# A float32 expert stage with the tokens as stationary operand in place of a split one with the weights as stationary operand

### What is the reference?

```python
def _expert_choice_ffn(h, w_router, w_gate, w_up, w_down):
    B, L, D = h.shape
    cap = EXPERT_CAPACITY_FACTOR * L // N_EXPERTS
    aff = jax.nn.softmax(jnp.einsum('bld,de->ble', h, w_router).astype(jnp.float32), axis=-1)
    gates, idx = lax.top_k(jnp.swapaxes(aff, 1, 2), cap)
    xg = jax.vmap(lambda hb, ib: hb[ib])(h, idx)
    a = jax.nn.silu(jnp.einsum('becd,edf->becf', xg, w_gate)) * jnp.einsum('becd,edf->becf', xg, w_up)
    y = jnp.einsum('becf,efd->becd', a, w_down) * gates[..., None].astype(h.dtype)
    return jax.vmap(lambda ib, yb: jnp.zeros((L, D), yb.dtype).at[ib.reshape(-1)].add(yb.reshape(-1, D)))(idx, y)
...
        h = h + _expert_choice_ffn(_rms(h, ln2_g[l]), w_router[l], w_gate[l], w_up[l], w_down[l])
```

### What does the change do?

The splitting goes away: weights and tokens are multiplied as plain float32. The tokens become the stationary operand (128 of them, `xT[:, k, :]`) and 512 columns of the weights stream past, straight from the slot the DMA filled. There are nine slots of 2 MB, again 12 chunks an expert. The two left-over tokens, padded with zeros to 32, are a stationary operand of 32 columns; their products for four different stretches of 512 weight columns go to the partitions 0, 32, 64 and 96 of one PSUM bank, one after another in the program. For gate and up they are issued once per half of the gated width, after four chunks, and in the down product after each chunk. silu and the product with `up` leave rows of tokens (`a_main`, `a_rest`), which TensorE transposes for the down product; the result comes out in rows of tokens and isn't transposed. The expert loop is unrolled.

The diff, where runs of more than three removed lines (all in the functions shown above), semaphore names and unchanged waits are left out:

```diff
...
 PADW = 8
 LP = L + 2 * PADW
 ROUNDS = -(-CAP // 8)
-SLOT = 8 * 512
+SLOT = 4 * 1024
 FT = FF // P
...
+RING = 9
+HALF, HN = FF // 2, 512
+CH = 12
+Q = 32
+A_BANK, B_BANK, R_BANK, T_BANK = 0, 2, 4, 6
+XT_USES, USES = 3, 9
 SMALL = 204160
...
+        w_slot = [at(f"w_slot{i}", i * 4 * SLOT, [4, 1024]) for i in range(RING)]
+        place = [RING * 4 * SLOT]
+        def next_at(name, shape):
             here = place[0]
...
+            place[0] += -(-int(np.prod(shape)) * 4 // 32) * 32
+            return at(name, here, shape)
+        xg, xgx, y_sb, yx_sb, y_odd = (next_at(n, [D]) for n in ("xg", "xgx", "y", "yx", "y_odd"))
+        xT, xT_rest = next_at("xT", [KD, P]), next_at("xT_rest", [KD, Q])
+        a_main = [next_at(f"a_main{h}", [HALF]) for h in (0, 1)]
+        a_rest = [next_at(f"a_rest{h}", [HN]) for h in (0, 1)]
+        aT, aT_rest = next_at("aT", [FT, P]), next_at("aT_rest", [FT, Q])
         assert place[0] <= SMALL
         nc_rest = [SMALL]
...
+            def load(n):
+                e, c = n // CH, n % CH
+                if c < 8:
+                    h, part, up = c // 4, (c % 4) // 2, c % 2
+                    src = (w_gate, w_up)[up][0, e, 512 * part:512 * part + 512, HALF * h:HALF * h + HALF]
+                else:
+                    src = w_down[0, e, 512 * (c - 8):512 * (c - 8) + 512, :]
+                sp.dma_start(w_slot[n % RING][:], src.rearrange("(k p) n -> p k n", p=P)).then_inc(s_w[n % RING], 16)
             sp.wait_ge(scores, 6 * NT)
-            load(0, 0)
+            load(0)
             sp.wait_ge(scores, 8 * NT)
-            load(0, 3)
+            load(3)
...
+            for n in (1, 2, 4, 5, 6, 7):
+                load(n)
+            for b in range(2):
+                sp.wait_ge(s_table[b], 16 * ((NT + 1 - b) // 2))
+                sp.wait_ge(s_sums[b], 16 * ((NT + 1 - b) // 2))
+            sp.wait_ge(h2_ready, NT)
+            load(8)
+            for n in range(RING, E * CH):
+                sp.wait_ge(chunk_done, n - RING + 1)
+                load(n)
             sp.wait_ge(s_scat, 16 * E)
             sp.wait_ge(s_scatx, 16 * E)
             sp.dma_start(out[0], sums[META:L, :]).then_inc(s_out, 16)
...
             def gather(e):
...
+                if e:
+                    pool.wait_ge(moe_tr, USES * (e - 1) + XT_USES)
+                    pool.wait_ge(s_gath, 16 * e)
+                    pool.wait_ge(s_gathx, 16 * e)
+                pool.indirect_dma_start(xg[:, :], None, table, bass.IndirectOffsetOnAxis(ap=idx[:, 0, e:e + 1], axis=0)
                                         ).then_inc(s_gath, 16)
-                pool.indirect_dma_start(xgx, None, table, bass.IndirectOffsetOnAxis(ap=gidx[0:CAPX, 1:2], axis=0)
+                pool.indirect_dma_start(xgx[0:CAPX, :], None, table,
+                                        bass.IndirectOffsetOnAxis(ap=idx[0:CAPX, 1, e:e + 1], axis=0)
                                         ).then_inc(s_gathx, 16)
...
+            def scatter(e):
+                if e:
                     pool.wait_ge(s_scat, 16 * e)
                     pool.wait_ge(s_scatx, 16 * e)
...
+                pool.wait_ge(y_taken, e + 1)
+                pool.indirect_dma_start(sums, bass.IndirectOffsetOnAxis(ap=idx[:, 0, e:e + 1], axis=0), y_sb[:, :], None,
                                         compute_op=ALU.add).then_inc(s_scat, 16)
...
+                pool.wait_ge(yx_ready, e + 1)
+                pool.indirect_dma_start(sums, bass.IndirectOffsetOnAxis(ap=idx[0:CAPX, 1, e:e + 1], axis=0),
+                                        yx_sb[0:CAPX, :], None, compute_op=ALU.add).then_inc(s_scatx, 16)
...
+            pool.memset(xgx[0:Q, :], 0.0).then_inc(rest_zero, 1)
+            pool.wait_ge(rest_zero, 1)
+            gather(0)
+            for e in range(E):
+                if e + 1 < E:
                     gather(e + 1)
...
+                scatter(e)
...
+            def act_takes(done, dst, src):
+                act.wait_ge(moe_tr, done)
+                act.activation(dst, src, ACT.Copy).then_inc(act_took, 1)
+            def take_x(e):
+                done = USES * e
+                act_takes(done + 1, xT[:, 0:4, :], PS[:, T_BANK, :].rearrange("p (k r) -> p k r", k=4))
+                act_takes(done + 3, xT_rest[:, :, :], PS[:, T_BANK, 0:KD * Q].rearrange("p (k r) -> p k r", k=KD))
+            def silu_main(e, h):
+                act.wait_ge(gate_done, 2 * e + h + 1)
+                if e:
+                    act.wait_ge(moe_tr, XT_USES + USES * (e - 1) + 3 * h + 2)
+                act.activation(a_main[h][:, :], two_banks(A_BANK), ACT.Silu).then_inc(silu_ready, 1)
+            def silu_rest(e, h):
+                act.wait_ge(chunk_done, CH * e + 4 * h + 4)
+                if e:
+                    act.wait_ge(moe_tr, XT_USES + USES * (e - 1) + 3 * h + 3)
+                act.activation(a_rest[h][0:2 * Q, :], PS[0:2 * Q, R_BANK + h, :], ACT.Silu).then_inc(silu_rest_ready, 1)
+            def take_y(e):
+                act.wait_ge(y_done, e + 1)
+                if e:
+                    act.wait_ge(s_scat, 16 * e)
+                act.activation(y_sb[:, :], two_banks(B_BANK), ACT.Identity, scale=gat[:, 0, e:e + 1]).then_inc(y_taken, 1)
+                act.wait_ge(chunk_done, CH * e + CH)
+                if e:
+                    act.wait_ge(yx_sum, 2 * e)
+                for c in range(2):
+                    g = (2 + c) * Q
+                    act.activation(y_odd[0:CAPX, HN * c:HN * c + HN], PS[g:g + CAPX, R_BANK, :], ACT.Copy
+                                   ).then_inc(y_odd_taken, 1)
+            def expert(e):
+                done = XT_USES + USES * e
+                silu_main(e, 0)
+                silu_rest(e, 0)
+                act_takes(done + 1, aT[:, 0:4, :], PS[:, T_BANK, :].rearrange("p (k r) -> p k r", k=4))
+                act_takes(done + 3, aT_rest[:, 0:8, :].rearrange("p (b j) r -> p j b r", b=2),
+                          PS[:, T_BANK, 0:8 * Q].rearrange("p (j b r) -> p j b r", j=4, b=2))
+                silu_main(e, 1)
+                silu_rest(e, 1)
+                act_takes(done + 4, aT[:, 8:12, :], PS[:, T_BANK, :].rearrange("p (k r) -> p k r", k=4))
+                if e + 1 < E:
+                    take_x(e + 1)
+                take_y(e)
+            take_x(0)
+            for e in range(E):
                 expert(e)
-            expert(E - 1, last=True)
-            take_y(E - 1, 0)
-            take_y(E - 1, 1)
         @block.vector
         def _(dve):
...
                 dve.tensor_copy(dst, PS[0:rows, 4, n * E:(n + 1) * E]).then_inc(route_ready, 1)
...
+            def dve_takes(done, dst, src):
+                dve.wait_ge(moe_tr, done)
+                dve.tensor_copy(dst, src).then_inc(dve_took, 1)
+            def take_x(e):
+                dve_takes(USES * e + 2, xT[:, 4:8, :], PS[:, T_BANK + 1, :].rearrange("p (k r) -> p k r", k=4))
+            def hidden(e, h):
+                dve.wait_ge(silu_ready, 2 * e + h + 1)
+                dve.wait_ge(up_done, 2 * e + h + 1)
+                dve.tensor_tensor(a_main[h][:, :], two_banks(B_BANK), a_main[h][:, :], ALU.mult).then_inc(a_ready, 1)
+                dve.wait_ge(silu_rest_ready, 2 * e + h + 1)
+                dve.tensor_tensor(a_rest[h][0:2 * Q, :], PS[2 * Q:4 * Q, R_BANK + h, :], a_rest[h][0:2 * Q, :], ALU.mult
+                                  ).then_inc(a_rest_ready, 1)
+            def sum_rest(e):
+                for c in range(2):
+                    dve.wait_ge(y_odd_taken, 2 * e + c + 1)
+                    if e and c == 0:
+                        dve.wait_ge(s_scatx, 16 * e)
+                    dve.tensor_tensor(yx_sb[0:CAPX, HN * c:HN * c + HN], PS[Q * c:Q * c + CAPX, R_BANK, :],
+                                      y_odd[0:CAPX, HN * c:HN * c + HN], ALU.add).then_inc(yx_sum, 1)
+                dve.wait_ge(yx_sum, 2 * e + 2)
+                dve.tensor_scalar(yx_sb[0:CAPX, :], yx_sb[0:CAPX, :], gat[0:CAPX, 1, e:e + 1], None, ALU.mult
+                                  ).then_inc(yx_ready, 1)
+            def expert(e):
+                done = XT_USES + USES * e
+                hidden(e, 0)
+                dve_takes(done + 2, aT[:, 4:8, :], PS[:, T_BANK + 1, :].rearrange("p (k r) -> p k r", k=4))
+                hidden(e, 1)
+                dve_takes(done + 5, aT[:, 12:16, :], PS[:, T_BANK + 1, :].rearrange("p (k r) -> p k r", k=4))
+                dve_takes(done + 6, aT_rest[:, 8:16, :].rearrange("p (b j) r -> p j b r", b=2),
+                          PS[:, T_BANK + 1, 0:8 * Q].rearrange("p (j b r) -> p j b r", j=4, b=2))
+                if e + 1 < E:
+                    take_x(e + 1)
+                sum_rest(e)
+            take_x(0)
+            for e in range(E):
                 expert(e)
-            expert(E - 1, last=True)
-            set_gates(E - 1)
         @block.tensor
         def _(pe):
...
             ins.then_inc(ids_tr, 1)
...
+            def act_bank_free(uses):
```

(248 more changed lines are left out.)

223 lines of the change are left out of this document (removed).

### Where does the old version spend its time?

One profiled execution on the slowest core, in us unless ns is written; L12 is line 12 of the kernel. 1 busy time (PEld: TensorE's weight loads), 2 busy tenths in 40 slices (PEclk: granted clock), 3 DMA queues, 4 the chain that ended last, 5 costly groups with the idle time before them and its releaser, 6 DMA issues.

```text
span 2248.4 us, 40140 instructions
## 1 busy us (share of the span) xinstructions
PE 1885.2 (84%) x15654; PEld 1678.8 (75%) x15654; DVE 1582.2 (70%) x1750; ACT 1306.8 (58%) x1752; POOL 866.6 (39%) x594
## 2 busy tenths in 40 slices
PE   5998789996990489889889898898988989889885
PEld 4797667765540389789789797887978979889784
DVE  4149968886639688678677776776866768667672
ACT  4136667775221267567576675765756657567572
POOL 1056610000210365364472553725527346264370
PEclk7999989997895699999998898998989989899897
DMA  5112564411441499899898898988989889889793
GB/s 173 29 41 89 133 154 86 81 54 38 161 168 60 132 305 329 275 289 313 267 332 256 274 310 254 327 263 274 311 254 300 287 263 322 256 273 310 243 291 89
DMA packets 442755, 487.07 MB, mean 217 GB/s; under 512 B 12368, under 2 KB 424656, under 8 KB 442496
## 3 DMA queue, kind: packets, MB, share of 16 engines
q1 hardware_dynamic: 433600, 456.35, 63.3%
q0 software_dynamic: 9088, 29.83, 6.1%
HBM read 456.31 MB, written 34.01 MB: 218 GB/s over the span
## 4 chain that ended last, share of the span: by engine, by line
PE 60%; POOL 14%; DVE 10%; ACT 7%; issue 7%; DMA 1%; POOLq 0%; DVEq 0%; ACTq 0%; SPq 0%
PE PS L1563 14%; PE PS L1584 12%; PE PS L1566 7%; PE PS L1587 6%; POOL a_hl L619 5%; PE PS L1372 3%; PE PS L1505 3%; POOL act_f L616 3%; ACT w_hi L873 3%; PE PS L1348 2%; PE PS L1333 2%; POOL sums L596 2%; PE PS L1424 2%; POOL a_bf L617 2%; PE PS L1404 2%
## 5 line engine op out<-in xcount | busy, mean ns | idle before, releaser
L1212 DVE TENSOR_TENSOR w_lo<-raw,w_hi 128x2048 bf16<-128x2048 f32 x384 | 893.1, 2326 | 149.2 <-ACT w_hi L873 141.6
L873 ACT ACTIVATE w_hi<-raw 128x2048 fp32r<-128x2048 f32 x384 | 732.1, 1907 | 2.4 <-issue 2.4
L1563 PE MATMUL PS<-x_hl,w_hi 128*128 128x260 f32 x4096 | 617.2, 293 | 2.0 <-DVE x_bf L1254 1.3
L1563 PEld LDWEIGHTS PS<-x_hl,w_hi 128*128 128x128 f32 x4096 | 521.2, 189 | 7.1 <-DVE gu L1225 3.0
L1584 PE MATMUL PS<-a_hl,w_hi 128*128 128x260 f32 x2048 | 330.2, 320 | 114.8 <-POOL a_hl L619 106.4
L1584 PEld LDWEIGHTS PS<-a_hl,w_hi 128*128 128x128 f32 x2048 | 299.1, 220 | 118.4 <-issue 117.0
L1566 PE MATMUL PS<-x_bf,w_lo 128*128 128x130 bf16 x4096 | 328.7, 222 | 0.0
L616 POOL TENSOR_TENSOR act_f<-silu,gu 128x260 f32<-128x260 f32 x112 | 141.3, 1262 | 389.3 <-ACT silu L890 389.3
L619 POOL TENSOR_TENSOR a_hl<-act_f,a_hl 128x260 fp32r<-128x260 f32 x112 | 268.7, 2399 | 14.2 <-ACT a_hl L897 12.0
L1566 PEld LDWEIGHTS PS<-x_bf,w_lo 128*128 128x128 bf16 x4096 | 238.5, 98 | 26.0
L901 ACT ACTIVATE ypart<-PS 128x130 f32<-128x130 f32 x128 | 35.7, 279 | 266.2 <-PE PS L1587 266.2
(11 more groups left out here) (169 smaller groups left out, 2665.0 us busy)
## 6 DMA issues: line engine op xcount, KB each, us to landing
raw<-in_w_gate SPq DMA_DIRECT2D x128, 1024.0 KB, 5.7
raw<-in_w_up SPq DMA_DIRECT2D x128, 1024.0 KB, 8.2
raw<-in_w_down SPq DMA_DIRECT2D x128, 1024.0 KB, 7.4
stk<-parts POOLq DMA_DIRECT2D x24, 520.0 KB, 9.3
w_raw<-in_w_in SPq DMA_DIRECT2D x12, 512.0 KB, 4.4
parts<-stage SPq DMA_DIRECT2D x16, 346.0 KB, 2.9
w_out_r<-in_w_out SPq DMA_DIRECT2D x2, 2048.0 KB, 17.7
sums<-out_half SPq DMA_DIRECT2D x16, 256.0 KB, 2.0
```

The lines of the kernel that those rows point to most:

```text
L873: act.activation(w_hi[c % CUT][:, 2048 * h:2048 * h + 2048], raw[c % RAW][:, 2048 * h:2048 * h + 2048], ACT.Copy).then_inc(hi_ready, 1)
L1212: dve.tensor_tensor(w_lo[c % CUT][:, cols], raw[c % RAW][:, cols], w_hi[c % CUT][:, cols].bitcast(F32), ALU.subtract).then_inc(lo_ready, 1)
L1563: pe.matmul(PS[:, bank, 0:2 * CAP], hi[:, k, f * P:(f + 1) * P], x_hl[:, k, :], start=k == 0, stop=False, skip_group_check=True)
```

### How fast was the old version?

| what | value |
|---|---|
| time, median of two runs | 2251.82 us (2248.1 and 2255.55) |
| span of the profiled execution | 2248.4 us |
| mean granted TensorE clock | 0.901 |
| TensorE matmul busy (PE) | 1885.2 us, 84% |
| TensorE weight load busy (PEld) | 1678.8 us, 75% |
| VectorE (DVE), ScalarE (ACT), GpSimd (POOL) busy | 70%, 58%, 39% |
| HBM read | 456.31 MB |
| granted clock and DMA rate, 1440 to 1530 us | 0.91, 283 GB/s |

### Did it help?

New time over old: 1.1226, so slower.

The kernel after takes 2529.23 us (median of 2527.36 and 2531.09) against 2251.82 us before: ratio 1.1226, 95% interval 1.1193 to 1.1259, 12% slower.

A forecast was written before the change was run, and what follows sets the result against it. TensorE's chain in the experts was taken to set the time: 768 us up to the first product, 16 x 129 = 2064 us for the experts and a tail near 26 us gave 2858 us, range 2530 to 2930.

The forecast's parts named there:

- the price of a plain float32 product: In the experts, one product with 512 moving columns costs about 0.86 us, the 96 main ones 82.6 us an expert.
- the rest of the sum: Beside the products: transposes about 5 us an expert, weights at 195 GB/s not the limit, a tail near 26 us.
- The strongest way to the other side: In the experts, left-over products hide completely behind main ones: 87.6 us an expert, 2196 us in all; given little chance.
- the step that halved the overlap: In the experts' left-over products, only neighbours overlap, four take about the time of two: 41.3 us, making 129 us an expert.
- the low end of the range: For the whole kernel, all four quarters running together gives about 2530 to 2620 us; the range starts at 2530.
- The case of full overlap: In the experts, left-over products on all four quarters run together: 20.6 us an expert, about 2530 to 2620 us in all.

### Why the direction was right and the size wrong

**Main cause of the outcome.** TensorE sets the end, and its work for an expert grew by more than the waits that went away. Before, an expert took 91.1 us, of which TensorE was busy for 89%, 81 us, and waited for 10.1 us, 7.4 us of them for the split of the hidden values. After, it takes 109.75 us and waits for 0.34 us: 83.7 us for the plain float32 products of the 128 tokens, 21.4 us for the products of the two left-over tokens, 4.6 us for transposes and that wait. Times 16, that is 298 us more; the first product starts 21.6 us earlier, which gives the measured 277 us. Two runs bear it out: with 84 of the 96 left-over products of each expert left out, an expert took 92.4 us and the kernel 2247.0 us, beside 2242.3 us for the one before, so the main products alone just use up what the missing waits gave; with the main products read as bfloat16, at the same number of products and bytes, it took 1801.4 us.

**Not in the prediction: the clock.** Part of the 81 us before ran at the lower clock. Behind a wait, 16 products of the hidden values took 3.84 us, at a granted clock of 0.50, and 2.16 us later in the same expert, at 1.00; it was 0.91 over an expert. By an estimate from such rows (five groups of products behind the two waits, each against a later one of its kind) that was some 5 us an expert. After, TensorE hardly waits and its granted clock is 1.00. So the change won back more than the 10.1 us of waits, and it still lost.

**Right: the price of a plain float32 product.** The prediction took 0.86 us for 512 columns from the output projection ahead of the experts and 82.6 us for the 96 main products. They took 83.7 us. The rows for that stood in the trace of before, in the same form and shape.

**Right: the rest of the sum.** About 5 us of transposes (4.6 with the wait), no wait for weights (DMA share 0.64, 243 GB/s), a tail of 22 us behind the last product, where 26 us had been put. The strongest way to the other side, that the left-over products hide behind the main ones, didn't happen: without most of them an expert was 17.4 us shorter, of the 18.4 us that they cost at their own pace.

**Wrong: the step that halved the overlap.** The left-over products use 32 columns, a quarter of TensorE's array, and each leaves two instructions, or records. The prediction argued that the two sit on the same quarter, that the second must follow the first, and that only neighbours overlap, so that four left-over products take the time of two: 41.3 us an expert. That was the author's estimate, and no run shows it. They took 21.4 us, 0.219 us a product, a quarter of the 0.87 us of a main product (3.97 of them in the time of one), and four records started in each step of 0.43 us. That term alone is 16 x 19.9 = 318 us too much, of the 329 us by which the forecast was over. The runs with other orders show how many instructions in a row on one quarter it takes to lose the overlap. Two products in a row (four records) kept it in full, 7.08 us for 32 products against 7.01, with four records still starting in each step, the first four within 40 ns. Four in a row took 15.78 us, and eight in a row lost most, 22.52 us. An overlap of four records at each change of quarter gives these last two times, as 36 and 52 steps of 0.43 us; it was read from the run with eight, and the 15.5 us for four were expected ahead of the run.

**Wrong: the low end of the range, and luck at it.** The case of full overlap was in the text, at 2530 to 2620 us, and was made the edge of the range in place of its likelier part. Its own sum, 768 + 16 x 108.2 + 26, is 2525 us; the range began 5 us above it. That the measured 2529 us is so near to this sum is luck: an expert took 109.75 us and not 108.2 us (25 us in all), and the first product started 21.6 us earlier. Of those 21.6 us, 11.1 are a shorter way from the routing to the gathered rows (6.8 us from the last routing transposes to the first transpose of the rows, against 17.8 us, of which one copy of row numbers on GpSimd, which the kernel after leaves out, took 8.7 us), and 2.7 us lie between there and the first product, where the tokens aren't split any more. The other 7.9 us arise ahead of the routing, and they aren't an effect of the change: six runs with the same code there reached that place between 735.1 and 744.4 us, and the kernel before at 744.6 us. So whether the time came out just below the range or just inside was chance.

### What carries over to other kernels?

When operands go from a split of float32r and bfloat16 to plain float32, price the new products from a float32 row of the same width in the old trace (0.86 us there, 0.87 us measured here), and set them against the waits that go: here 83.7 us of main products, 105 us with the left-over ones, against 81 us busy (some 5 us of them lost to the lower clock, by the estimate above) plus 10 us of waits. Here the few rows over 128 cost a whole set of streamed products, even on a quarter of the array: two tokens of 130 took 20% of the expert (21.4 of 109.75 us). If narrow products are spread over the quarters of the array, keep to four instructions in a row on one quarter (two plain float32 products), as far as these runs go: with 512 columns, 64 instructions took 7.08 us so, eight in a row took 2.3 times the 7.01 us of the kernel after (15.78 us), and sixteen 3.2 times (22.52 us).

### What did the runs show of the hardware?

- Products on four quarters of 32 columns, with 512 moving float32 columns each, ran at full overlap, four records in each step of 0.43 us, while each reads a different stretch of weights from all 128 partitions (32 products in 7.01 us).
- With 4, 8 and 16 records in a row per quarter, 64 records take 7.08, 15.78 and 22.52 us, which is 16, 36 and 52 steps of 0.43 us; 36 and 52 are 64 less four records for each of seven and three changes of quarter.
- The loads of 2 MB slots, in rows of 1024 columns, ran at 402 GB/s over 800 us with the main products read as bfloat16; the kernel before, with halves of 1 MB in rows of 256 columns, had shown 317 GB/s at a DMA share of 0.99.
- TensorE, which waited for nothing longer than 0.34 us over 1500 us, had a granted clock of 1.00 throughout; before, with waits of 7.4 and 2.7 us in each expert, it was 0.92, and 16 equal products took 3.84 us behind a wait, at a granted clock of 0.50, and 2.16 us later, at 1.00.
- The same code ahead of the experts took between 735.1 and 744.4 us up to the last routing transposes in six runs.
